# Moving the mixer norm's sums, the next tile's norm and the z and q projections between slots

### Which function is being tuned?

```python
h = h + 0.5 * (1.0 + g1) * _swiglu(_ada_norm(h, norm_ffn1[l], sh1, sc1), wg1, wu1, wd1)
u = _ada_norm(h, norm_mix[l], sh2, sc2)
h = h + (1.0 + g2) * _token_mix(u, ...)      # z, xbc, dt, q, k, v = u @ w_in
h = h + 0.5 * (1.0 + g3) * _swiglu(_ada_norm(h, norm_ffn2[l], sh3, sc3), wg2, wu2, wd2)

def _swiglu(u, wg, wu, wd):                  # D_FF = 2816
    return (silu(u @ wg) * (u @ wu)) @ wd
def _ada_norm(h, gain, shift, scale):
    return _rms(h) * gain * (1.0 + scale) + shift
```

### Which lines change?

The diff changes the slots in which things are done, and with them the orders on the queues.

- Norm B: both groups of sums stand in slot 0 of `pre`; the first used to stand in the down stage (m = 6). Its first squares go to `sqA`.
- Norm A of the next tile: squares, sums and root are at f = 14 to 17, not at f = 18 to 20 and in the down stage. The products and affine steps stay at m = 2 to 5. To have `x` in time, it is loaded at slabs 3 and 4, not 5 to 8.
- z projections go from slots 15, 19, 23, 27 to 15, 16, 18, 19; q projections from 17, 21, 25, 29 to 17, 20, 23, 26.
- `hold` of the norms' banks becomes 4.0 and 3.0 slots (5.0 and 6.5 before).
- The stores of `x` are issued behind slabs 0 and 1 of the weights, not behind slabs 2 and 3; this holds for the second part too.
- `decay_in` is one slot earlier; the casts of the second part's weights are issued at f = 6 and 8, not after f = 21.

```diff
--- before.py
+++ after.py
@@ -344,7 +344,7 @@
 
 
             step_now = [0.0]; free_at = {4: 0.0, 5: 40.0, 6: 40.0, 7: 40.0}
-            hold = {"nA": 5.0, "nB": 6.5, "yo": 2.5, "y": 2.0, "zq": 1.6, "sf": 1.6, "sb": 1.6, "cb": 1.4, "seg": 1.6, "pv": 2.0, "om": 1.5, "yb": 1.6}
+            hold = {"nA": 4.0, "nB": 3.0, "yo": 2.5, "y": 2.0, "zq": 1.6, "sf": 1.6, "sb": 1.6, "cb": 1.4, "seg": 1.6, "pv": 2.0, "om": 1.5, "yb": 1.6}
 
             def bank(key):
                 b = min(free_at, key=lambda k: (free_at[k], k))
@@ -473,11 +473,11 @@
                 m.then_inc(*mm.tick(c)); freed[b] = read
 
             def pre(i):
-                q_at = {17: 0, 21: 1, 25: 2, 29: 3}; z_at = {15: 0, 19: 1, 23: 2, 27: 3}
+                q_at = {17: 0, 20: 1, 23: 2, 26: 3}; z_at = {15: 0, 16: 1, 18: 2, 19: 3}
                 for s in range(38):
                     if i == LASTF and s in att and s < 6: attention(*att[s])
                     if (i, s - 2) in late_at: modulate(late_at[i, s - 2])
-                    if s == 0: norm_sum(sqB, s_sqB, s_ssB, "B", i, 1)
+                    if s == 0: norm_sum(sqA, s_sqB, s_ssB, "B", i, 0); norm_sum(sqB, s_sqB, s_ssB, "B", i, 1)
                     if s == 5:
                         kv(i, 0)
                         if not is_far(i): kv(i, 1)
@@ -612,7 +612,8 @@
                             m = e.matmul(ps[b + 1][:, 0:512], wu[w % 2][:, kc, j * 128:(j + 1) * 128], u1[:, kc, :], start=kc == 0, stop=kc == KC - 1)
                         m.then_inc(*s_u.tick((i, f)))
                         if i == 0 and 3 <= f < 15: modulate(5 + f)
-                        if i + 1 < NT1 and f == 20: norm_sum(sqA, s_sqA, s_ssA, "A", i + 1, 0)
+                        if i + 1 < NT1 and f == (15 if i else 20): norm_sum(sqA, s_sqA, s_ssA, "A", i + 1, 0)
+                        if 0 < i < NT1 - 1 and f == 16: norm_sum(sqA, s_sqA, s_ssA, "A", i + 1, 1)
                         next(side, None); step_now[0] += 1.0
                 for m in range(8):
                     if m < 4: q.wait_ge(*s_h.at((i, 20 + m // 2)))
@@ -625,8 +626,7 @@
                         for f in range(11):
                             o = e.matmul(ps[m % 4][:, 0:512], wd[w % 3][:, f, :], h1[:, 11 * k + f, :], start=k + f == 0, stop=k == 1 and f == 10)
                         o.then_inc(*s_d.tick((i, m, k)))
-                        if k == 0 and i + 1 < NT1 and m == 0: norm_sum(sqA, s_sqA, s_ssA, "A", i + 1, 1)
-                        if k == 0 and i < NT1 and m == 6: norm_sum(sqB, s_sqB, s_ssB, "B", i, 0)
+                        if k == 0 and i == 0 and m == 0: norm_sum(sqA, s_sqA, s_ssA, "A", i + 1, 1)
                         next(side, None); step_now[0] += 1.0
 
         def act_program(q):
@@ -638,6 +638,8 @@
 
             def squareA(i, k):
                 if k == 1: q.wait_ge(*s_ssA.at((i, 0)))
+                elif i > NT1: q.wait_ge(*s_ssA.at((i - 1, 1)))
+                elif i > 1: q.wait_ge(*s_ssB.at((i - 2 if i < NT1 else LASTF, 0)))
                 elif i > 0: q.wait_ge(*s_ssA.at((i - 1, 1)))
                 square(i, k, sqA, None, s_sqA)
 
@@ -903,23 +905,27 @@
                     e.activation(out=th[f % 2], in_=ps[(f % 2) * 2][:, 0:512], func=AF.Tanh, scale=0.5).then_inc(*s_th.tick((i, f)))
                     if i == 0 and f % 2 == 0 and f < 20: cast32(f // 2 + 1)
                     if i == 0 and 2 <= f < 14 and f % 2: ada_cast(6 + f)
-                    if i + 1 < NT1 and f in (18, 20):
-                        if f == 18: q.wait_ge(*s_xl[(i + 1) % 2].at((i + 1, 3)))
-                        squareA(i + 1, f // 20)
+                    if i + 1 < NT1 and f in ((14, 15) if i else (18, 20)):
+                        k = f % 2 if i else f // 20
+                        if k == 0: q.wait_ge(*s_xl[(i + 1) % 2].at((i + 1, 3)))
+                        squareA(i + 1, k)
+                    if 0 < i < NT1 - 1 and f == 17: root("A", i + 1, s_ssA, s_rsA)
                     next(side, None)
                 for m in range(8):
-                    if i + 1 < NT1 and m == 1: root("A", i + 1, s_ssA, s_rsA)
+                    if i == 0 and m == 1: root("A", i + 1, s_ssA, s_rsA)
                     if i + 1 < NT1 and 2 <= m < 6:
                         if m == 2: q.wait_ge(*s_u.at((i, FC - 1)))
                         affine("A", i + 1, 0, u1, (2 * m - 4, 2 * m - 3))
                     if i < NT1 and m == 5:
                         q.wait_ge(*s_x.at((i, 3)))
-                        if i > 0: q.wait_ge(*s_ssB.at((i - 1, 1)))
-                        square(i, 0, sqB, None, s_sqB)
+                        if i < LASTF: q.wait_ge(*s_ssA.at((i + 1, 1)))
+                        else: q.wait_ge(*s_ssB.at((i - 1, 0)))
+                        square(i, 0, sqA, None, s_sqB)
                     next(side, None)
                     next(side, None)
                 if i < NT1:
-                    q.wait_ge(*s_x.at((i, 7))); q.wait_ge(*s_ssB.at((i, 0)))
+                    q.wait_ge(*s_x.at((i, 7)))
+                    if i > 0: q.wait_ge(*s_ssB.at((i - 1, 1)))
                     square(i, 1, sqB, None, s_sqB)
 
         def dve_program(q):
@@ -1294,7 +1300,7 @@
                 e.tensor_tensor(out=heads(xw2[BN.get(c, 0) % 2]), in0=xs3, in1=bc(wb, 2, 64), op=ALU.mult).then_inc(*s_xw.tick(c))
 
             def pre(i):
-                q_at = {17: 0, 21: 1, 25: 2, 29: 3}
+                q_at = {17: 0, 20: 1, 23: 2, 26: 3}
                 for s in range(38):
                     if 2 <= s < 5 and i < LASTF: by_rstd("B", i, rstd, (range(3), range(3, 6), (6, 7))[s - 2])
                     if i == LASTF and 18 <= s < 18 + NB:
@@ -1314,7 +1320,7 @@
                         q.wait_ge(*s_qr.at((i, k)))
                         e.tensor_tensor(out=heads(qf), in0=heads(qf), in1=bc(qss, 2, 64), op=ALU.mult).then_inc(*s_qn.tick((i, k)))
                     for c, j, a, k in at_step(i, s):
-                        if a == -1 and c < NH: q.wait_ge(*s_tab.at(k)); decay_in(c)
+                        if a == -2 and c < NH: q.wait_ge(*s_tab.at(k)); decay_in(c)
                         if a == 1: q.wait_ge(*s_tab.at(k)); weighted(c)
                     yield
 
@@ -1408,12 +1414,11 @@
                 for f in range(FC):
                     if i == 0 and f % 2 == 0 and f < 20: cast32(f // 2 + 1)
                     if i == 0 and f in (8, 9): cast_in(f - 8, s_cw0)
-                    next(side, None)
-                if 0 < i < NT1:
-                    for _ in range(per):
+                    if 0 < i < NT1 and f in (6, 8):
                         k = next(second, None)
                         if k is not None and k < 11: cast_up(1, k)
                         elif k is not None: cast_down(1, k - 11)
+                    next(side, None)
                 for m in range(8):
                     if i == 0 and m > 1: q.wait_ge(*s_32d.at(2 * m)); cast_in(m, s_cw1)
                     if i + 1 < NT1:
@@ -1583,8 +1588,12 @@
                     if l: q.wait_ge(*s_cg.at(l * 11 + s)); q.wait_ge(*s_cu.at(l * 11 + s))
                     e.dma_start(out=wg[w % 2], in_=wgb[l][s].rearrange("p (kc f) -> p kc f", f=256)).then_inc(*s_wg[w % 2].tick(w))
                     e.dma_start(out=wu[w % 2], in_=wub[l][s].rearrange("p (kc f) -> p kc f", f=256)).then_inc(*s_wu[w % 2].tick(w))
-                    if i > 0 and (is_own(i - 1) or i > NT1) and s in (2, 3): store_x(i - 1, 2 * s - 4); store_x(i - 1, 2 * s - 3)
-                    if 0 < i < NI - 1 and 5 <= s < 9:
+                    if i > 0 and (is_own(i - 1) or i > NT1) and s in (0, 1): store_x(i - 1, 2 * s); store_x(i - 1, 2 * s + 1)
+                    if 0 < i < LASTF and 3 <= s < 5:
+                        q.wait_ge(*nt_at(("B", i - 1, 7)))
+                        if is_own(i - 1): q.wait_ge(*s_xo[(i - 1) % 2].at((i - 1, 3)))
+                        load_x(i + 1, 2 * s - 6); load_x(i + 1, 2 * s - 5)
+                    if LASTF <= i < NI - 1 and 5 <= s < 9:
                         if i <= NT1: q.wait_ge(*nt_at(("B", i - 1, 7)))
                         if is_own(i - 1) or i > NT1: q.wait_ge(*s_xo[(i - 1) % 2].at((i - 1, 3)))
                         load_x(i + 1, s - 5)
```

### Where does the old version spend its time?

How to read it: one execution, slowest core, us unless ns; L and a number is a source line. 1 busy time by engine, 2 the same in 40 slices (tenths; PEclk the granted TensorE clock), 3 DMA queues, 4 the chain that set the end, 5 groups by cost and what they waited for, 6 DMA issues and landing times.

```text
span 4087.8 us, 61387 instructions; the slowest of 8 cores (4064.8 to 4087.8 us)
## 1 busy us (share of the span) xinstructions
PE 3727.0 (91%) x20268; PEld 1788.6 (44%) x20268; DVE 1733.5 (42%) x2907; ACT 1561.6 (38%) x2373; POOL 1147.9 (28%) x1050
## 2 busy tenths in 40 slices
PE   3468998989999999999999999998599999999999
PEld 1223444545454444444444444443244444444444
DVE  3123446464545546464233333333544345334433
ACT  3223343443444343544443444444323323333321
POOL 1111415252433425261221122110323223222320
PEclk9778999999999999999999999998699999999999
DMA  8997656666666666566656555553356546556545
GB/s 249 270 246 202 170 190 158 197 171 179 179 174 190 160 188 168 183 151 177 216 172 198 173 182 173 178 177 108 76 173 213 159 154 209 167 159 194 180 132 171
DMA packets 447555, 732.04 MB, mean 179 GB/s; under 512 B 102512, under 2 KB 259568, under 8 KB 447248
## 3 DMA queue, kind: packets, MB, share of 16 engines
q1 hardware_dynamic: 361744, 637.24, 50.5%
q0 software_dynamic: 56272, 25.53, 5.5%
q10 hardware_dynamic: 29232, 65.35, 5.2%
HBM read 669.40 MB, written 104.25 MB: 189 GB/s over the span
## 4 chain that ended last, share of the span: by engine, by line
PE 78%; DVE 6%; SPq 5%; DMA 4%; issue 3%; ACT 2%; POOL 1%; DVEq 0%; ACTq 0%; POOLq 0%
PE ps L606 21%; PE ps L612 21%; PE ps L626 17%; PE ps L396 5%; PE ps L403 3%; PE ps L553 3%; PE ps L420 2%; PE ps L366 1%; POOL nt L1253 1%; SPq L1454 1%; DMA wgs<-wgb 1%; SPq L1460 1%; DMA wds<-wdb 1%; PE ps L389 1%; DMA wdb<-wds 1%
## 5 line engine op out<-in xcount | busy, mean ns | idle before, releaser
L606 PE MATMUL ps<-u,wgs 128*128 128x512 bf16 x4224 | 1024.6, 386 | 76.4 <-ACT wgs L872 29.0
L626 PE MATMUL ps<-h,wds 128*128 128x512 bf16 x4224 | 999.6, 392 | 36.2 <-DVE wds L1171 29.6
L612 PE MATMUL ps<-u,wus 128*128 128x512 bf16 x4224 | 1010.0, 382 | 1.0 <-DMA wus<-wub 1.0
L1225 DVE SCALAR_TENSOR_TENSOR th<-th,ps 128x512 f32<-128x512 f32 x528 | 362.8, 687 | 823.2 <-ACT th L903 814.2
L626 PEld LDWEIGHTS ps<-h,wds 128*128 128x128 bf16 x4224 | 416.8, 100 | 534.9 <-issue 100.1
L606 PEld LDWEIGHTS ps<-u,wgs 128*128 128x128 bf16 x4224 | 405.2, 99 | 559.4 <-issue 127.8
L612 PEld LDWEIGHTS ps<-u,wus 128*128 128x128 bf16 x4224 | 417.0, 99 | 512.9 <-issue 25.0
L1253 POOL TENSOR_TENSOR nt<-xa,rstd 128x512 f32<-128x512 f32 x304 | 380.5, 1284 | 542.5 <-ACT rstd L649 535.1
L903 ACT ACTIVATE th<-ps 128x512 f32<-128x512 f32 x528 | 313.8, 594 | 509.1 <-PE ps L606 499.0
L1227 DVE TENSOR_TENSOR h<-ps,th 128x512 bf16<-128x512 f32 x528 | 365.2, 692 | 137.7 <-PE ps L612 103.5
L1238 DVE SCALAR_TENSOR_TENSOR xa<-ps,Gm,xa 128x512 f32<-128x512 f32 x192 | 144.0, 750 | 541.4 <-PE ps L626 540.0
(11 more groups left out here) (259 smaller groups left out, 3463.4 us busy)
## 6 DMA issues: line engine op xcount, KB each, us to landing
wgs<-wgb SPq DMA_DIRECT2D x253, 512.0 KB, 4.5
wus<-wub SPq DMA_DIRECT2D x253, 512.0 KB, 5.7
wds<-wdb SPq DMA_DIRECT2D x368, 352.0 KB, 3.5
wr<-winb ACTq DMA_DIRECT2D x89, 512.0 KB, 4.5
xa<-xT SPq DMA_DIRECT2D x64, 512.0 KB, 6.6
wab<-w_ada SPq DMA_DIRECT2D x20, 1024.0 KB, 13.5
DG<-DGD ACTq DMA_DIRECT2D x114, 160.0 KB, 4.4
X<-xa SPq DMA_DIRECT2D x32, 512.0 KB, 7.8
```

Of the source, the lines that this page charges most:

```text
L606: m = e.matmul(ps[b][:, 0:512], wg[w % 2][:, kc, j * 128:(j + 1) * 128], u1[:, kc, :], start=kc == 0, stop=kc == KC - 1)
L612: m = e.matmul(ps[b + 1][:, 0:512], wu[w % 2][:, kc, j * 128:(j + 1) * 128], u1[:, kc, :], start=kc == 0, stop=kc == KC - 1)
L626: o = e.matmul(ps[m % 4][:, 0:512], wd[w % 3][:, f, :], h1[:, 11 * k + f, :], start=k + f == 0, stop=k == 1 and f == 10)
L1225: e.scalar_tensor_tensor(out=th[f % 2], in0=th[f % 2], scalar=1.0, in1=ps[b][:, 0:512], op0=ALU.add, op1=ALU.mult).then_inc(*s_sg.tick((i, ...
```

### How long did it take before?

| | us |
|---|---|
| median of 3 runs | 4081.7 (4068.53 to 4430.31) |
| the profiled execution | 4089.33 |
| its span, slowest core | 4087.8 (cores 4064.8 to 4087.8) |
| TensorE busy | 3727.0 (91%) |
| TensorE in four groups: L606, L612, L626, and L396 | 1024.6, 1010.0, 999.6, 217.4 |
| VectorE, ScalarE, GpSimd busy | 1733.5, 1561.6, 1147.9 |
| TensorE busy from 1240 to 1400 us (own tiles) | 151.99 of 160, granted clock 0.99 |
| TensorE busy from 2200 to 2360 us (far tiles) | 160.00 of 160, granted clock 1.00 |

### Faster or slower?

New time over old: 1.0196, so slower.

The change made the kernel slower: the ratio of its runs to those of the kernel before is 1.0196, with a 95% interval from 1.0123 to 1.0268 (4153.5 and 4156.4 us against 4068.5 and 4081.7 us). So it is slower beyond the noise; whether by more than 2% stays open. The median over all of its runs, 4190.0 us, includes runs that were disturbed on one die and isn't used. The profiled execution took 4156.4 us, that of the kernel before 4089.3 us.

The account below looks back on a forecast made before the run. The prediction took TensorE to bound the kernel, with at most 120 us to win in the own-tile stage. Its sum was 4082 - 46 - 25 + 20 = 4031 us, 8 times in 10 between 3970 and 4085.

Parts of the forecast that it names:

- 71 had been forecast to be won: Own tiles' down stages: 46 us from norm A's root waits plus 25 us from decay-matrix and smaller waits.
- The waits for norm A's root gone: Down stage: the chunk's matmul no longer waits for the root's bank, seven times, 31.1 us; with slow matmuls 46 us.
- Half of the wait for the decay matrices and of the smaller waits gone: Down stage: earlier last q step and decay_in halve the 19.9 us wait and smaller ones; with dips 25 us.
- The matmuls themselves stay: TensorE: the change leaves the matmul work as it is; no us given.
- Other norm, cast and load moves lie off the path: Remaining moves of norms, casts and loads: claimed to lie off the path; no us given.
- Slab 1, behind the stores, stalls a little at each of 15 boundaries: SyncE's queue: slab 1's gate load stands behind two stores; 1 to 2 us stall per boundary, some 20 us.
- The clock: TensorE, own tiles: after a wait eleven matmuls took 4.68 us, usually 2.54; 3% of the clock is 40 us.
- The way to the other side: Late slab stalls all 15 boundaries by 4 us and halves the clock after: 90 us against 71 won, ending at 4100.

### Why was the prediction wrong: the gain came back as other waits, and the costs stayed?

The forecast was 4031 us, 1.2% faster; the kernel became 2.0% slower. **The main cause: the waits that the change took out of the down stage were not what bounded that stage. With the norms' slots, the early x, the bank table, the stores and the decay products changed, but q, z and the casts in their old slots, the 31.1 us that TensorE had waited for the norm's root were gone, and the wait for ypart, the first sum of a chunk's output on VectorE, grew from 18.9 to 49.9 us; the down stages of tiles 1 to 8 became 4 us shorter than the moved work explains, where 46 had been forecast. In the whole change q's new slots made 61 us of waits there, and the stages ended 12 us longer than the moved work explains, where 71 had been forecast to be won. The costs of the other moves then stood uncovered: 22 us in the gates of tiles 1 to 8 by the casts, and between 11 and 27 us in the second part by the stores of x.**

**Why ypart became later.** VectorE forms ypart behind the rope (the rotation) of a q step, eight small operations with two inputs in SBUF each. Alone each of the last six takes 0.21 to 0.25 us; beside GpSimd's products each takes 0.9 to 1.3 us and ends within 0.1 us of the end of one of these. In each of the eight tiles the rope ahead of the first chunk's ypart began about when y's matmuls ended. It took 5.3 us in the kernel before and 9.2 us with q, z and the casts in their old slots, so that ypart ended 6.7 and 10.4 us behind y (means over tiles and cores), and the state's matmul waits for it, since ypart is the reader of its bank. With GpSimd's products of the norm cut to 16 columns, a kernel that computes something else, the rope took 5.4 us and ypart ended 7.0 us behind y; the down stages of the eight tiles fell from 542.8 to 484.2 us with the same slots and banks. The Trainium skill says the same of the ports in "SBUF — State Buffer", section "Who interferes with whom": an instruction of VectorE with two inputs in SBUF contends with one of GpSimd that reads SBUF, and the pair of ports that they share is locked for one of them at a time. The traces agree, 0.23 against about 0.9 us for one operation.

What put more of GpSimd's work beside the rope is argued, not shown by a run of its own. The early root is not the likely one: the norm's products overlap this rope for 4.0 us before and 5.2 us after. The products for the decay matrices overlap it for 0 and 4.2 us. They were moved one slot earlier, from behind the next q step's normalisation in GpSimd's order to ahead of it, and stood there in the run with q, z and the casts in their old slots too. No run put them back, nor cut the norm's products in the kernel before. Four banks may be part of it: whether a fifth one would spare the state the wait for ypart was not tried. In the whole change q stands earlier, the rope ahead of ypart took 4.1 us, and ypart ended 1.6 us behind y; there the waits are for q's own chain, and how much of them comes from GpSimd is not shown.

**Step by step:**

- *The waits for norm A's root gone, and with them 46 us, slow matmuls included.* That the waits go is right; that the time is won is the step that failed. A wait that ended last was taken for the only one. TensorE's idle time in the down stages of tiles 1 to 8 was 83.1 us before, 95.4 us with the root early and q, z and the casts at their old place, and 94.9 us with the whole change.
- *Half of the wait for the decay matrices and of the smaller waits gone, 25 us, since q work would crowd VectorE less in the down stage.* Wrong as a gain. Two q steps lie in the down stage after the change as before, but three slots apart, not four. The wait for the decay matrices went from 19.9 to 14.1 us (to 9.4 with q, z and the casts in their old slots, the half that was forecast), and the waits for q's own chain came to 61 us, 1.5 of them there before: 27.7 for QT (the transposed q that is stored), 18.5 for qb (the rotated q), 15.2 for the square of q. QT is a single buffer, and ScalarE waited 42.9 us for its stores to land, 0 before. With q back in slots 21, 25 and 29 the waits for QT and the square vanished, ypart made TensorE wait 72.6 us, and the down stages fell by 13 us. The slots of z were never changed alone.
- *"The matmuls themselves stay".* Right: 41.6 us went from the down stages to the gates of tiles 1 to 8 and are no loss.
- *"Other norm, cast and load moves lie off the path".* Wrong for the casts. At f = 6 and 8 they meet the loads of x. In a 40 us stretch of one tile (1125 to 1165) the DMA engines were busy nearly throughout, and the casts' queue, q0, had them for 41.7% of the time though it moved only 1.97 MB:

```profile
q1 hardware_dynamic: 2741, 5.90, 56.3%
q0 software_dynamic: 3893, 1.97, 41.7%
...
xa<-xT SPq DMA_DIRECT2D x4, 512.0 KB, 15.0
wgs<-wgb SPq DMA_DIRECT2D x3, 512.0 KB, 14.4
...
wub<-wu POOLq DMA_DIRECT2D x2, 512.0 KB, 34.3
```

  Slab 5 was issued at 1138.28 us, and TensorE could begin on it at 1157.73 us, 19 us later. With the casts in later tiles the gates of tiles 1 to 8 fell from 985.8 to 964.9 us, most of the 26 us lost there, and those of tiles 9 to 14 rose by 19 us. In "DMA: Bandwidth & Descriptors", section "SWDGE vs HWDGE vs iDMA", the Trainium skill says that each DMA engine goes round robin between the queues of the two kinds. The landing of the slabs at 14.4 us, 4.8 in the median of the run, fits that; no run here separates it from plain lack of bandwidth.

- *Slab 1, behind the stores, stalls a little at each of 15 boundaries, 20 us.* The mechanism and its size are right for the second part: there TensorE waited 12.2 us for slab 1 (mean of the cores), about 2 us at each boundary of tiles 17 to 22, and with the stores behind slabs 2 and 3 again not at all; the gates of tiles 16 to 22 took 609.5 us, not 628.7. In tiles 1 to 8 slab 1 was waited for only 0.6 us in all; the weights that came late were slabs 4 and 5, 12.3 us, by casts and x together.
- *The clock.* That gaps are followed by slow matmuls was right. On the changed kernel, after the wait of 4.90 us for slab 5, eight matmuls took 3.57 us where 1.89 is usual; the granted clock was 0.50 (1.2 GHz) from 1157.8 to 1161.2 us, and 1.00 (2.4 GHz) from 1166 to 1168:

```profile
1157.73 3.57 PE L606 MATMUL ps<-u,wgs 128*128 128x512 bf16 x8 [4.90 <-DMA wgs<-wgb]
...
1166.19 1.89 PE L606 MATMUL ps<-u,wgs 128*128 128x512 bf16 x8
```

- *The way to the other side* was a late slab 1 that costs 90 us over all boundaries against 71 won. A slower kernel came, but not by that way: the 71 us were what failed, not the 20.

What stays open: how the rest of the loss divides. By the lengths of the stages, tile 0 left out, the change cost 37 us in tiles 1 to 8, 14 in tiles 9 to 14 and 11 in tiles 16 to 22, 62 us in all; the runs show 80 (4068.5 and 4081.7 against 4153.5 and 4156.4). Part of the difference is that the stages are medians of the cores and the time is that of the slowest: in the profiled executions the slowest core became 67 us later and the median one 56. An execution of the kernel before also differs from another by up to 13 us.

### What carries over to other kernels?

Before a wait is priced at its full length, look for the wait that would end next on the same engine: here ypart, already waited for 18.9 us in the kernel before, and the other readers of the same banks. When work of a side engine is moved by a slot, look at what it will then run beside: a chain of small operations on VectorE took 9.2 us and not 5.3 with more of GpSimd's products next to it. Casting transfers need slots where nothing with a deadline is loaded: here each place for them cost some 20 to 40 us (22 in the gates and 40 in the down stages of tiles 1 to 8, 19 in the gates of tiles 9 to 14).

### What was not expected of the hardware?

- VectorE's operation on 128x64 values with two SBUF inputs took about 0.22 us alone and 0.9 to 1.3 us beside GpSimd, four to six times as long; GpSimd's own operations took 1.03 to 1.09 us for 512 columns of bf16 in the stretches shown.
- The casting transfers held the DMA engines for 41.7% of a stretch of 40 us for 1.97 MB, where the plain ones took 56.3% for 5.90 MB: per byte 2.2 times as long (41.7 / 1.97 against 56.3 / 5.90), by the bytes that the profile counts.
